# A transformer block with an mLSTM: the fence behind the mLSTM taken out, tiles taken in the order in which they end, ScalarE's state copies one step later

## What was changed

- `fence` behind the mLSTM is taken out on all engines. The stage *out* begins with waits for single events instead.
- `J.order` lists the tiles as the mLSTM ends them (S: 4, 5, 3, 6, 2, 7, 1, 0; P: 1, 0, 3, 2, 5, 4, 7, 6). The k-th of them is projected, added, normed, goes through the feed-forward and is stored as the k-th; xmid is filled in that order.
- TensorE does the first three projections in steps n, n+1 and n+2 of the mLSTM, behind `ending`; VectorE the first two `gated` in its steps n and n+1.
- GpSimd issues the first wu once the last state is done, in P also after the state stores have landed; wd and the second pair after the first addition. SyncE issues the x loads after the last product U, the last two after the last mg.
- ScalarE copies the state of unit s-1, not s, in its step s, and only where the next unit of the chain is full; of the two loaded states it copies only chain 0's.
- Quarters 1 to 3 of the feed-forward go up, up, down, down; VectorE's squares and scalings likewise.

```diff
+            x.feeds = x.i + 1 < len(tiles) and full[x.i + 1]
+        J.order = [J.units[u].tile for u in J.ends]
@@ every engine's program
-            fence(q, 2 * ji + 1)
+            fence(q, ji + 1)
             tensor_mlstm(q, J)
-            fence(q, 2 * ji + 2)
@@ tensor_mlstm
+        rings = [Ring(t, where) for t in ps_p]
+        rings[0].freed = [(ml_dve, (j, "h", n - 1)), (ml_dve, (j, "C", n - 1))]
+        rings[1].freed = [(ml_act, (j, "hmT", J.order[7])), (ml_act, (j, "D", n - 1))]
+        rings[2].freed = [(ml_dve, (j, "Pm", n - 1)), (ml_dve, (j, "qs", n - 1))]
...
                 ending(J.units[s - 3])
+            if s >= n:
+                tensor_project(q, J, rings[0], s - n)
+    def tensor_project(q, J, big, k):
+        pe, j, ti = nc.tensor, J.s, J.order[k]
+        pb, freed = big.take((j, "out", k), oo_dve, j, "tmpx", k)
+        q.wait_ge(*freed)
+        q.wait_ge(*l_wo.of(j))
+        q.wait_ge(*ml_act.of(j, "hmT", ti))
...
@@ tensor_out
-        for ti in range(6):
-            project(ti)
+        for k in range(3, 6):
+            tensor_project(q, J, big, k)
...
         for qq in range(1, 4):
-            for g in range(2):
-                up(qq, g)
-                down(qq, g)
+            up(qq, 0)
+            up(qq, 1)
+            down(qq, 0)
+            down(qq, 1)
@@ scalar_mlstm
-            if x.next is not None:
+            if x.feeds:
                 q.wait_ge(*ml_dve.of(j, "C", x.u))
                 q.wait_ge(*ml_pe.of(j, "O", x.u))
                 act.copy(out=J.Cbs[x.ci][:], in_=J.Cst[x.ci][:])
...
-            if 0 <= s < n:
-                main(J.units[s])
+            if 0 <= s - 1 < n:
+                main(J.units[s - 1])
@@ vector_mlstm
+            if n <= s < n + 2:
+                vector_gated(q, J, s - n)
@@ vector_out, turn
+            if not J.isS:
+                q.wait_ge(*o_st.of(len(J.chains) - 1, "n"))
@@ gpsimd_out
+        q.wait_ge(*ml_dve.of(j, "C", len(J.units) - 1))
+        q.wait_ge(*ml_pe.of(j, "U", len(J.units) - 1))
+        if not J.isS:
+            q.wait_ge(*o_st.of(len(J.chains) - 1, "n"))
+        load_up(q, J, 0)
         for ti in range(8):
+            if ti == 1:
+                q.wait_ge(*ml_pe.of(j, "hm", J.order[7]))
+                load_down(q, J, 0)
+                load_up(q, J, 1)
+                load_down(q, J, 1)
@@ sync_mlstm, sync_out
-            q.wait_ge(*o_st.of(len(J.chains) - 1, "n"))
+        q.wait_ge(*ml_pe.of(J.s, "U", len(J.units) - 1))
+        for k, ti in enumerate(J.order):
+            if k == 6:
+                q.wait_ge(*ml_pool.of(J.s, "mg", J.order[7]))
+            nc.sync.dma_start(out=J.xmid[:, k, :], in_=J.xin[ti * 128:(ti + 1) * 128, :])
```

More of the change, by code:

```diff
@@ L539, in tensor_program @@
             tensor_attend(q, J, *rings)
-            fence(q, 2 * ji + 1)
-            tensor_mlstm(q, J)
-            fence(q, 2 * ji + 2)
-            rings = [Ring(t, where) for t in ps_p]
+            fence(q, ji + 1)
+            rings = tensor_mlstm(q, J)
             tensor_out(q, J, *rings)
@@ L867, in tensor_mlstm @@
                 ending(J.units[s - 3])
+            if s >= n:
+                tensor_project(q, J, rings[0], s - n)
+        return rings
+    def tensor_project(q, J, big, k):
[4 more added lines that the diff above has]
+        q.wait_ge(*ml_act.of(j, "hmT", ti))
+        for nb in range(2):
+            for c in range(8):
+                mm = pe.matmul(pb[:, nb * 512:(nb + 1) * 512], lhsT=J.hmaT[:, c, ti * 128:(ti + 1) * 128], rhs=J.wo[:, c, nb * 512:(nb + 1) * 512], start=c == 0, stop=c == 7)
+        mm.then_inc(*oo_pe(j, "out", k))
     def tensor_out(q, J, big, trs, sml):
         pe, j = nc.tensor, J.s
[L873 to L880, removed]
         def turn(g):
@@ L1122, in scalar_mlstm @@
         if J.isS:
-            for ci in range(2):
-                q.wait_ge(*l_st[ci].of(j, "st"))
-                act.copy(out=J.Cbs[ci][:], in_=J.Cst[ci][:]).then_inc(*ml_act(j, "Cb", ci, -1))
+            q.wait_ge(*l_st[0].of(j, "st"))
+            act.copy(out=J.Cbs[0][:], in_=J.Cst[0][:]).then_inc(*ml_act(j, "Cb", 0, -1))
         def ahead(x):
@@ L1555, in scaled @@
                 dve.tensor_tensor(out=J.tmpy[ti % 2][:], in0=where[(j, "dn", qq, ti)][:, :], in1=g2bc[:, J.cond, :], op=ALU.mult).then_inc(*up_dve(j, "tmpy", qq, ti))
[L1557 to L1560, removed]
+        for k in range(2, 6):
+            vector_gated(q, J, k)
+            normed(k - 2)
         turn(0)
         normed(4)
-        gated(6)
+        vector_gated(q, J, 6)
         normed(5)
-        gated(7)
+        vector_gated(q, J, 7)
         normed(6)
@@ L1573, in vector_out @@
         for qq in range(1, 4):
-            for g in range(2):
-                squares(qq, g)
-                scaled(qq, g)
+            squares(qq, 0)
+            squares(qq, 1)
+            scaled(qq, 0)
+            scaled(qq, 1)
     def gpsimd_program(q):
@@ L1860, in sync_out @@
                 sync_norm(q, jobs[1], ti)
-        for ti in range(8):
-            q.wait_ge(*up_pool.of(J.s, "xmid", 3, ti))
-            nc.sync.dma_start(out=J.yout[ti * 128:(ti + 1) * 128, :], in_=J.xmid[:, ti, :]).then_inc(*o_y[ti // 4](J.s, ti))
+        for k, ti in enumerate(J.order):
+            q.wait_ge(*up_pool.of(J.s, "xmid", 3, k))
+            nc.sync.dma_start(out=J.yout[ti * 128:(ti + 1) * 128, :], in_=J.xmid[:, k, :]).then_inc(*o_y[k // 4](J.s, k))
     def up_before(qq, g, fb, n):
```

32 lines of the change are left out of this document (13 added, 19 removed).

## What the kernel has to compute

```python
h  = rmsnorm(x) * (1 + sc1) + sh1
mq, mk, mv, mo, gates, q_lat, kv_lat, k_rope = split(h @ w_in)
hm = mlstm_bidir(mq, mk, mv, gates, C0, n0, m0)      # 4 heads of 128, both directions, summed
hm = rmsnorm(hm) * sigmoid(mo)                       # per head
ha = attention(mla_queries(q_lat), mla_keys_values(kv_lat, k_rope))   # 8 heads
x  = x + g1 * (concat(hm, ha) @ w_out)
h2 = rmsnorm(x) * (1 + sc2) + sh2
x  = x + g2 * (square(relu(h2 @ w_mlp_up)) @ w_mlp_down)      # 1024 -> 4096 -> 1024
# mLSTM over chunks, per direction: intra-chunk part (q k^T with decay weights) v,
# plus q C of the carried state; C_new = decay * C + k^T (w v), and so with n and m
```

## Baseline

| | us |
|---|---|
| time, median of 3 runs | 1431.91 (1429.46 to 1445.61) |
| profiled execution, its own time | 1428.45 |
| its span on the slowest core (core 6) | 1427.4 (others from 1416.9) |
| PE busy | 1130.9 (79%) |
| DVE busy | 580.0 (41%) |
| ACT busy | 588.9 (41%) |
| POOL busy | 415.1 (29%) |

### One profiled run, no edit

One profiled execution on the slowest core, in us unless ns is written; L12 is line 12 of the kernel. 1 busy time (PEld: TensorE's weight loads), 2 busy tenths in 40 slices (PEclk: granted clock), 3 DMA queues, 4 the chain that ended last, 5 costly groups with the idle time before them and its releaser, 6 DMA issues.

```text
span 1427.4 us, 18661 instructions; the slowest of 8 cores (1416.9 to 1427.4 us)
## 1 busy us (share of the span) xinstructions
PE 1130.9 (79%) x6232; PEld 565.5 (40%) x6232; DVE 580.0 (41%) x954; ACT 588.9 (41%) x1106; POOL 415.1 (29%) x355
## 2 busy tenths in 40 slices
PE   0578777679999465789999986896556677999998
PEld 0234433324444344344444432443334434444443
DVE  1113334745444357443333341226545835333332
ACT  2054545779999323321121124366763223112111
POOL 2010103220000648513433430111214642343243
PEclk9898999989999698799999998898668779999999
DMA  9980130062331300791716684000011789171502
GB/s 170 161 152 30 30 104 1 1 100 34 60 60 30 59 1 1 166 165 24 118 27 121 91 200 109 14 13 17 1 28 34 49 148 185 33 118 17 103 24 95
DMA packets 67569, 103.31 MB, mean 72 GB/s; under 512 B 12116, under 2 KB 38228, under 8 KB 67476
## 3 DMA queue, kind: packets, MB, share of 16 engines
q0 software_dynamic: 41696, 64.02, 29.9%
q1 hardware_dynamic: 25780, 38.10, 10.4%
HBM read 152.94 MB, written 11.68 MB: 115 GB/s over the span
## 4 chain that ended last, share of the span: by engine, by line
PE 61%; DVE 11%; ACT 10%; issue 7%; DMA 6%; POOL 2%; another core or an unknown queue 1%; DVEq 0%; ACTq 0%; SPq 0%; POOLq 0%
PE pbig_p L912 16%; PE psm_p L900 15%; PE pbig_p L583 5%; PE pbig_h L733 4%; PE pbig_p L879 4%; PE pbig_h L759 4%; PE pbig_p L602 3%; DMA wi_S<-w_in 3%; DMA xt_P<-xp 2%; ACT Eb_S L1092 1%; PE psm_p L569 1%; PE pbig_p L592 1%; ACT junk L948 1%; DMA xt_S<-xs 1%
## 5 line engine op out<-in xcount | busy, mean ns | idle before, releaser
L1092 ACT ACTIVATE Eb_S<-pbig_h,ssk_S 128x1024 bf16<-128x1024 f32 x144 | 150.5, 1130 | 8.4 <-PE pbig_h L733 8.4
L1759 POOL TENSOR_TENSOR xmid_S<-xmid_S,tmpy_S 128x1024 f32<-128x1024 f32 x32 | 75.0, 2345 | 153.3 <-DVE tmpy_S L1555 153.3
L1759 POOL TENSOR_TENSOR xmid_P<-xmid_P,tmpy_P 128x1024 f32<-128x1024 f32 x32 | 75.0, 2345 | 151.6 <-DVE tmpy_P L1555 151.6
L912 PE MATMUL pbig_p<-wd_S,ub_S 128*128 128x512 bf16 x512 | 114.2, 383 | 3.2 <-DVE ub_S L1546 3.2
L900 PE MATMUL psm_p<-h2T_S,wu_S 128*128 128x512 bf16 x512 | 113.7, 383 | 3.0 <-ACT rl_S L1188 3.0
L900 PE MATMUL psm_p<-h2T_P,wu_P 128*128 128x512 bf16 x512 | 113.6, 383 | 3.0 <-ACT rl_P L1188 3.0
L912 PE MATMUL pbig_p<-wd_P,ub_P 128*128 128x512 bf16 x512 | 112.3, 379 | 0.0
L1188 ACT ACTIVATE rl_P<-psm_p 128x512 bf16<-128x512 f32 x64 | 38.1, 597 | 173.2 <-PE psm_p L900 173.2
L1188 ACT ACTIVATE rl_S<-psm_p 128x512 bf16<-128x512 f32 x64 | 38.0, 596 | 167.6 <-PE psm_p L900 166.9
L759 PE MATMUL pbig_h<-Eb_S,V_S 128*128 128x512 bf16 x288 | 88.3, 383 | 4.6 <-DVE ocp_S L1357 4.3
L733 PE MATMUL pbig_h<-QT_S,KT_S 96*128 96x512 bf16 x288 | 87.1, 384 | 3.8 <-ACT ssk_S L1070 2.9
(11 more groups left out here) (425 smaller groups left out, 2038.4 us busy)
## 6 DMA issues: line engine op xcount, KB each, us to landing
xt_S<-xs SPq DMA_DIRECT2D x16, 512.0 KB, 6.6
wabb_S<-w_ada POOLq DMA_DIRECT2D x8, 1024.0 KB, 9.8
wu_S<-w_up POOLq DMA_DIRECT2D x4, 2048.0 KB, 24.4
wd_S<-w_dn POOLq DMA_DIRECT2D x4, 2048.0 KB, 35.2
wu_P<-w_up POOLq DMA_DIRECT2D x4, 2048.0 KB, 22.7
wd_P<-w_dn POOLq DMA_DIRECT2D x4, 2048.0 KB, 34.2
waba_S<-w_ada POOLq DMA_DIRECT2D x4, 1024.0 KB, 25.6
xmid_S<-xs SPq DMA_DIRECT2D x8, 512.0 KB, 13.8
```

The lines of the kernel that those rows point to most:

```text
L912: mm = pe.matmul(pb[:, nb * 512:(nb + 1) * 512], lhsT=J.ub[g][:, fb, tt * 128:(tt + 1) * 128], rhs=J.wd[qq % 2][:, fb, nb * 512:(nb + 1) * ...
L1092: act.activation(out=J.Eb[n % 3][:], in_=where[(j, "st", n)][:, :], func=AF.Exp, scale=J.ssk[:, i, h:h + 1]).then_inc(*at_act(j, "E", n))
L1759: pool.tensor_tensor(out=J.xmid[:, ti, :], in0=J.xmid[:, ti, :], in1=J.tmpy[ti % 2][:], op=ALU.add).then_inc(*up_pool(j, "xmid", qq, ti))
```

## Measured

The kernel now needs 3.0% less time.

| | before | changed |
|---|---|---|
| median, us | 1433.49 (1429.46 to 1445.61) | 1393.93 (1389.91 to 1417.04) |
| profiled execution, its own time | 1428.45 | 1397.6 |
| span by core, median of the eight | 1423.6 | 1384.2 |

The ratio is 0.9701 (95% interval 0.9619 to 0.9783), taken without the one disturbed run of 1417.04: 31 to 55 us faster, 40 by the medians. A second measurement on another chip gave 0.9711 (0.9656 to 0.9767). Forecast was 1391.

What follows compares the result with a forecast made beforehand. A ring through ScalarE's queue was taken to bound the mLSTM. S 20.8 us (13.0 + 0.5 + 4.6 + 2.7) and P 17.6 (13.1 + 4.5) made 38.4 off 1428.45, giving 1390; median forecast 1391, range 1382 to 1411.

Steps and rivals of the forecast that it cites:

- the ring through ScalarE's queue: mLSTM first visits: state copy, kT copy, scores and Pm wait in turn, one unit per 5.25 us; later copies unbind it.
- First visits: mLSTM units on a tile's first visit: 3.4 us each in S, 2.9 in P; gains 13.0 and 13.1 us.
- Second visits of S: S's mLSTM, Pm(17) to Pm(23): 3.8 us for the first unit, 5.2 for five others; gain 2.6 us.
- loss at unit 23: End of S's mLSTM: unit 23's product waits longer for Cb(22), behind unit 21's small ScalarE instructions; 2.1 us lost.
- sum of the mLSTM: Both mLSTM stages: 13.0 and net 0.5 us in S, 13.1 us in P.
- End of S: S, mLSTM to projections: first projection starts right behind the third-last unit's transposes; gain 4.6 us (3 to 5.2).
- End of P: P, mLSTM to feed-forward transposes: earlier projections, limited by state stores and x loads; gain 4.5 us.
- "slower" rival: P: state stores share their queue with x loads; train of 46.5 us takes twice as long, total 1437; chance 0.03.
- TensorE idling between projections for additions: Projections at the mLSTM's end: a sign that would show the prediction wrong; no size given.
- Feed-forward order: Feed-forward in pairs, up, up, down, down: covers the 3.18 us wait in S's down(3,1); gain 2.7 us.
- low clock rival: mLSTM first visits: the clock stays low, gains only 3.9 us in S and 5.5 in P; total 1408; chance 0.14.
- rule on VectorE and GpSimd: S second visits: two-SBUF-input VectorE and SBUF-reading GpSimd instructions block each other; only hm is hit, units 5.2 us.

Runs made afterwards that it cites:

- e1: Changed kernel with ScalarE's state copies put back into the unit's own step, everything else as changed; ratio 0.9923 to the kernel before.
- e2: Kernel before with ScalarE's later copies alone; fence, x loads and both orders as before; ratio 0.9756 to the kernel before.
- e3: Changed kernel without the later copies and with the old feed-forward order (up, down, up, down) in quarters 1 to 3; ratio 0.9972 to the kernel before.
- e7: Changed kernel with a unit's state copy ahead of two small ScalarE instructions where the next unit is of the same chain; 1388.96 us, ratio 0.9654.
- e6: Changed kernel with quarters 1 to 3 of the feed-forward back to up, down, up, down; ratio 0.9712 to the kernel before.
- e10: Changed kernel, but P's x loads are issued only when the last state store has landed; 1388.69 us, ratio 0.9687 to the kernel before.
- e5: The changed kernel itself measured once more, on another chip; ratio 0.9711 to the kernel before.
- e4: Changed kernel with P's n states stored in one transfer of 32 rows of 512 bytes, not eight of single elements; 1383.49 us, ratio 0.9607.
- e8: Changed kernel with both P's n states in one contiguous store and the earlier state copy of unit 22; 1377.72 us, ratio 0.9575.
- e9: Kernel before with ScalarE's later copies and P's n states in one contiguous store, fence kept; 1396.64 us, ratio 0.9749.

## Review

### Why the prediction was right, and where not

The time came out 3 us above the forecast of 1391. Its gain of 38.4 us was 26.6 (mLSTM) + 9.1 (the two ends) + 2.7 (feed-forward); measured were 32.0 and 7.7, and no more than 1 us for the last. So the first term was 5.4 too small and the other two some 3 to 4 together too large, and that the sum is this close is partly luck. The forecast also says that the median of the runs lies 3.5 us above the profiled execution and then adds only 1; by its own terms it would have been 1393.5.

- **What bounds the kernel** (the ring through ScalarE's queue): right, shown by e1 and e2.
- **First visits:** forecast 3.4 us per unit in S and 2.9 in P; measured 3.21 and 2.7. I had mixed in the lower clock level by a part of its old share of the time; it went to none. The ground that I gave, that a fuller TensorE has meant more clock in this stage, is not what the earlier trace rows show: 60% busy stands at 0.91 there and 71% at 0.76. The rows give 13.65 for the seven units of S (12.3 forecast) and 15.1 for the eight of P (13.1): 3.4 us of the miss.
- **Second visits of S:** gain 2.6 forecast, 4.66 measured (32.39 to 27.73). I took 3.8 for the first unit and 5.2 for the five others; it was 3.21, 3.93, 5.48 and 5.04 three times, so the full GpSimd bound comes in one unit later, and is 5.04 rather than 5.2. The loss at unit 23 was forecast as 2.1 (its terms add up to 1.9 to 2.7) and measured as 6.37 - 4.26 = 2.1.
- **The sum of the mLSTM:** 26.6 forecast, 32.0 measured. The term is mis-sized, the mechanism right.
- **End of S:** 4.6 forecast, 5.2 measured, and 5.5 with the fence alone (e3).
- **End of P: this step failed.** I took 4.5 of 1.6 to 7.2; measured 2.5 in the profiled execution (40.8 to 38.3), and 0.8 and -0.3 in e7 and e6, which have the same end. I had let the stores land as late behind the last U as before, 13.4 us, and the x loads follow. They landed 20.8 us behind it in core 6, and 13.9 before against 18.9 after by the median of the cores. The loads ran beside the stores (e10), which the "slower" rival had named; it priced them at a doubling of the train, 46.5 us, and it was 2 to 9. The prediction had also named TensorE idling between projections for additions as a sign that it is wrong, and this came: the 6.12 us in the rows of P's end. It did not reach up(0,0) as a wait for weights, but up(0,0) gained only 1.2 in all (52.0 to 50.8).
- **Feed-forward order: this step failed too.** 2.7 forecast, nothing to 1 us measured (e5 and e6, and the stages of all runs). I followed the late squares to the first product that reads them, and not the projection banks that VectorE empties only after all squares.
- **The low clock rival** is refuted: 1.00 in the first visits of S and P. TensorE still pauses in every unit (busy 83%), at the upper level throughout. The prediction cited the Trainium skill, TensorE: Matmul & The Clock Gate, section A second HAM failure mode, for a clock that goes up and down between such pauses; the trace of the changed kernel doesn't show it in these stretches; in S's second visits, at 0.86 with TensorE busy 64%, the clock still moves between its two levels.
- **The rule on VectorE and GpSimd** (the Trainium skill, SBUF — State Buffer, section Who interferes with whom) agrees with the rows: with GpSimd 95% busy, hm, with two SBUF inputs, takes 1.24 to 1.68 us in the six from 531 to 559 us in S, and the reduction with one input 0.67 each time.

### What to carry to other kernels

When a fence goes, list what it waited for and who needs that next: the wait moves to the first consumer, and transfers that the fence kept apart now share the engines. An engine's queue in the middle of a ring is worth an offset by one step before anything is made faster. An instruction order that takes work ahead of a late engine helps only if nothing else in that piece needs the same engine.

### What the runs showed of the hardware

- Storing 4096 single elements of 4 bytes cost about 0.10 us of a DMA engine each by the median of the cores, 0.14 in the stretch shown of core 6 (e4 against the changed kernel). The packets of 512 bytes beside them took 96 ns instead of 27. The train of stores took 44 to 53 us from first issue to release; the same 16 KB as 32 rows of 512 bytes were landed 9.7 us after their issue, beside the x and weight loads.
- With such stores under way SyncE's own issuing stalls: in the rows above one o_n issue takes 4.14 us and another 0.50 (0.50 to 5.12 over the eight), and the eight x issues take 9.80 us; in e4 the eight take 4.01 (medians of the cores 9.4 and 4.6). P's mLSTM was 1.8 to 4.5 us longer than the median of its kernel in 10 of the 72 cores profiled with such stores (before, changed, e1, e2, e3, e5, e6, e7, e10), and never more than 0.7 longer in the 24 of e4, e8 and e9. That the stores cause it is my reading; no run singles it out.
